# A second pass over all experts that ends three steps early, with paired table loads and gates grouped by 32 tokens

## The chip, the core and the metric

The kernel runs on one core of one Trainium2 chip. The metric is device time in microseconds (us). The kernel before takes 3031.58 us, the median of three runs (3030.74 to 3034.68). One further execution was profiled; it took 3024.6 us, of which 3022.8 lie between its first and its last instruction (the span).

The core has five instruction streams: TensorE (PE, with its weight loads PEld), VectorE (DVE), ScalarE (ACT), GpSimd (POOL) and SyncE (SP). SP issues nearly all plain DMAs, in program order, to one queue (q1 in the profile). POOL issues the indirect gathers to another (q0). Both queues are served by the same 16 DMA engines.

## What is computed

One layer of an encoder over 1024 tokens of width 1024. A token mixer (a convolution branch and an attention branch) comes first; the change does not touch it. Then comes a layer that retrieves single-neuron experts, 128 x 128 of them:

```
def block(xb):                                   # 128 tokens
    q = (xb @ w_q).reshape(128, 8, 2, 128)
    v1, i1 = top_k(q[:, :, 0] . keys_1, 16); v2, i2 = top_k(q[:, :, 1] . keys_2, 16)
    top_s, pos = top_k(all sums v1 + v2, 16);  idx = the experts of pos
    gate = softmax(top_s)
    act  = gelu(xb . expert_u[idx])              # per token and head, 16 experts
    return sum over (head, expert) of gate * act * expert_v[idx]
x = layer_norm(alpha * x + peer(x))
```

Each token thus uses 8 heads times 16 experts. An expert has a row of `expert_u` and a row of `expert_v`, 4 KB each.

## The kernel before

**Two ways to the same sum.** Of the eight blocks of 128 tokens, six go by gathers: for each block, head and pick, POOL gathers 128 rows of 8 KB (an expert's row of U and of V side by side in `uv`, 1 MB a gather). DVE forms the dot product with U's half (`dots`), ACT applies Gelu and the gate and writes a diagonal matrix (`expert_weights`), PE multiplies the diagonal with V's half into PSUM (`experts`). A *turn* is one head of one block, 16 gathers; it has eight *steps* of two gathers. There are 48 turns, 384 steps. The gathered rows stand in a ring of eight slots, so POOL can be four steps ahead; a slot is free when `experts` has used it.

The last two blocks (`DENSE`, 256 tokens) take no gathers. They run densely over all experts, and this *second pass* lies beside turns 32 to 47 of the first. It is counted here in steps from 0, at the start of turn 32. It has two stages:

- The U stage, steps 0 to 91 (`U_STEPS`). The U table comes transposed in 128 tiles of 512 KB. `u_tile` multiplies a tile with the 256 tokens on PE, `dense_act` applies Gelu, and the results go to DRAM in 16 chunks (`acts`). In steps 64 to 87 (`G_STEP0`, `G_STEPS`) 64 calls of `g_group` also spread the gates of four tokens each into a 128 x 128 table per token; ACT collects them in `g_out` and SP stores them (`spread`), one store for 16 tokens.
- The V stage, steps 92 to 127 (`V_STEPS` = 36). For every tile of V, ACT rounds it to a short format (`round_v`), DVE forms the rest (L2520), and PE makes three products for each of two blocks and two halves (`v_tile`, 12 matmuls). The weights are act times gate: SP loads both back (`load_act`, `load_g`), DVE multiplies (L2532), ACT rounds (`round_w`), DVE forms the rest (L2514). One such piece serves four tiles; there are 32.

**What sets the order.** Every engine's list is written out: for each step, `dots` and picks on DVE, `expert_weights` and then `dense` on ACT, `dense` and then `experts` on PE. Step s works on tiles `u_first(s)` to `u_first(s+1)`, spread evenly (1.39 a step in the U stage, 3.56 in the V stage). An engine that waits holds up all that stands behind it. SP's list is one sequence too: each load waits until its slot is free, and what is behind it waits as well.

**Slots.** U tiles have six slots, V tiles six for the raw tile and six for each rounded part. `load_u(n)` waits until tile n-6 is used, `load_v(n)` the same by `v_used`, `round_v(n)` too. The slabs that the first pass's queries need (head weights, `load_slab_late`) are loaded from the same list; slab 13 is the one that PE needs first in turn 32 (`queries_chunk`, L1197), ahead of that step's `u_tile` and `experts`.

**The end.** After step 127 the last gathered block is finished (`merge`, `y_out`, `finish`), then the two dense blocks one after the other (`dense_finish`), each with its sum, its norm and its store.

Of the kernel before, what the change touches and what calls it, by code (L numbers as in the profile page):

```python
# [195 lines left out]
V_STEPS = 36  # L196
U_STEPS = TURNS * STEPS - U0 - V_STEPS
# [4 lines left out]
GROUPS = DENSE * P // 4  # L202
USLOTS = 6
VSLOTS = 6
# [8 lines left out]
def g_first(o):  # L213
    return GROUPS * o // G_STEPS


def g_full(i):

    return G_STEP0 + next(o for o in range(1, G_STEPS + 1) if g_first(o) >= GROUPS // 16 * (i + 1))

# [21 lines left out]

def dense_head(k):
    return (1 + k // DENSE) % PH


def build(nc, xT_d, x_d, w_proj_d, w_v_d, w_mix_d, w_out_d, slabs_d, uv_d, ut_d, cols_d, bv_d,
          b_out_d, ln1_g_d, ln1_b_d, ln2_g_d, ln2_b_d, g_d, act_d, out_d):
    ctx = ExitStack()
    with ctx:  # L250
# [25 lines left out]
        v_hi_bytes = overlay("v_hi_bytes", 176, 184, F32R)  # L276
# [77 lines left out]
        def slab_halves(c):  # L354
# [42 lines left out]
        u_slot = [at(kib, KD, P) for kib in (80, 84, 88, 72, 76, 68)]  # L397
        v_raw = [at(kib, D) for kib in (168, 172, 64, 68, 72, 76)]
        v_lo_r = ([x_lo_bytes[:, i * D:(i + 1) * D] for i in (2, 3)]
                  + [x_hi_bytes[:, i * D:(i + 1) * D] for i in range(4)])  # L400
        v_hi_r = ([v_hi_bytes[:, i * D:(i + 1) * D] for i in range(2)]
                  + [wv_hi_bytes[:, i * D:(i + 1) * D] for i in (3, 0, 1, 2)])
# [4 lines left out]
        g_in = [at(16 + 8 * i, 16, CH * 16) for i in range(2)]  # L407
        g_out = [at(168 + 8 * i, NKEY, 16) for i in range(2)]
# [171 lines left out]
        u_in = [Again(xT_in[i], 32 if i < PAIRS else 16) for i in range(USLOTS)]  # L580
# [13 lines left out]
        v_in = [Again(wbranch_in[i], 32) for i in range(4)] + [Again(xT_in[i], 16) for i in (6, 7)]  # L594
# [4 lines left out]
        act_loaded = [Again(u_in[i].sem, u_in[i].spent + 16 * len(range(i, NT, USLOTS))) for i in range(4)]  # L599
# [46 lines left out]
        def _(sp_eng):  # L646
# [83 lines left out]

            def load_w_late(m):
# [91 lines left out]
            def load_u(n):  # L823

                if n == 0:
# [10 lines left out]
            def store_g(i):  # L836
                wait_again(sp_eng, g_read, 4 * (i + 1))
# [1930 lines left out]
```

## Time and profile before

| what | value |
|---|---|
| median of three runs | 3031.58 us |
| the profiled execution | 3024.6 us |
| its span | 3022.8 us |
| PE busy in the span | 2626.0 us (87%) |
| DVE, ACT, POOL busy | 2326.7, 1214.7, 968.8 us |
| moved by DMA | 1100.78 MB, mean 364 GB/s |
| gathers, queue q0 | 805.36 MB, 65.3% of the 16 engines' time |
| SP's loads and stores, queue q1 | 292.17 MB, 25.4% |
| mean granted clock of PE | 0.923 |

A busy share is an average over the span. The DMA engines are at or near full use from about 400 us to 2960 us, so the table alone does not say what a stage waits for; the stages have to be read one by one. Times in the rows below are counted from the start of the span. Turn 32 starts at about 1775 us, the gates' part (steps 64 to 87) covers about 2284 to 2508, and the first V product starts at 2545.89.

### The profile page before, as it was taken

How to read it: one execution, taken by the hardware profiler on the slowest of the kernel's cores; microseconds unless marked ns; L12 is line 12 of the kernel's file. 1: busy time of each engine (PE TensorE's matmuls, PEld its weight loads, DVE VectorE, ACT ScalarE, POOL GpSimd, SP SyncE). 2: the span in 40 equal slices, each digit the busy share in tenths (PEclk: the TensorE clock that was granted, in tenths of full speed). 3: DMA queues.
4: the chain of work that ended last, by engine and by line, in shares of the span. 5: the costliest groups of instructions: out<-in, count | busy, mean ns of one | idle time of the engine just before them, and what ended most of it. 6: DMA issues, size and time to landing. Idle time of an engine off the chain costs nothing. (4 is left out here: it accounts for less than half of the span.)

```text
span 3022.8 us, 53559 instructions
## 1 busy us (share of the span) xinstructions
PE 2626.0 (87%) x20618; PEld 1525.0 (50%) x20618; DVE 2326.7 (77%) x4874; ACT 1214.7 (40%) x3012; POOL 968.8 (32%) x888
## 2 busy tenths in 40 slices
PE   9899878777897777778889789999999997989987
PEld 7677433223333333323333346666676775666665
DVE  7965577999879899967767777677778876777766
ACT  3254143333345555444334333333334333444443
POOL 0000144444445555644343432222232222212220
PEclk9999999888996777779998999999999998999998
DMA  4113699999999999999999999999999999999994
GB/s 165 63 56 140 255 397 419 409 405 417 406 419 419 418 414 420 419 421 421 417 419 413 419 395 380 404 395 398 399 411 385 413 391 358 398 376 381 389 384 157
DMA packets 210631, 1100.78 MB, mean 364 GB/s; under 512 B 19925, under 2 KB 52821, under 8 KB 103898
## 3 DMA queue, kind: packets, MB, share of 16 engines
q0 software_dynamic: 110592, 805.36, 65.3%
q1 hardware_dynamic: 99802, 292.17, 25.4%
q8 instruction: 160, 2.62, 0.3%
q14 instruction: 77, 0.63, 0.1%
HBM read 1061.79 MB, written 35.65 MB: 363 GB/s over the span
## 5 line engine op out<-in xcount | busy, mean ns | idle before, releaser
L953 POOL DMA_INDIRECT arena_high<-uv_dram,idx_now x768 | 925.9, 1206 | 1654.0 <-PE ps L1236 1514.4
L2404 DVE SCALAR_TENSOR_TENSOR arena_high<-arena_low,arena_high 128x1024 f32<-128x1024 f32 x768 | 921.9, 1222 | 263.8 <-DMA arena_high<-uv_dram,idx_now 257.9
L1236 PE MATMUL ps<-arena_high 32*32 32x512 f32 x12288 | 493.5, 670 | 261.4 <-ACT arena_high L1793 258.4
L1474 PE MATMUL ps<-arena_low 128*128 128x256 f32 x2048 | 462.9, 382 | 0.0
L1474 PEld LDWEIGHTS ps<-arena_low 128*128 128x128 f32 x2048 | 384.0, 190 | 107.7 <-issue 45.9
L1784 ACT ACTIVATE gcol<-hcol 128x2 f32<-128x2 f32 x384 | 77.5, 202 | 835.1 <-DVE arena_high L2404 834.5
L1236 PEld LDWEIGHTS ps<-arena_high 32*32 32x32 f32 x12288 | 94.4, 107 | 460.6 <-ACT arena_high L1793 361.4
L1197 PE MATMUL ps<-arena_low 128*128 128x512 f32 (+1 forms) x512 | 240.4, 612 | 1.1 <-issue 1.1
L1793 ACT ACTIVATE arena_high<-arena_high,wcol 128x32 f32<-128x32 f32 x768 | 204.9, 314 | 12.5
L1786 ACT ACTIVATE wcol<-gcol,arena_high 128x1 f32<-128x1 f32 x768 | 184.2, 287 | 12.6
L1197 PEld LDWEIGHTS ps<-arena_low 128*128 128x128 f32 x512 | 97.7, 203 | 157.3 <-issue 144.0
L325 PE MATMUL ps<-x_lo_bytes,w_hi_bytes 128*128 128x512 f32 x432 | 172.2, 399 | 0.0
L324 PE MATMUL ps<-wv_hi_bytes,w_hi_bytes 128*128 128x512 f32 x336 | 138.8, 413 | 26.3 <-DVE x_hi_bytes L2520 25.8
L1935 ACT ACTIVATE arena_low<-ps 128x512 f32<-128x512 f32 x64 | 38.2, 597 | 304.1 <-PE ps L1474 304.1
L2520 DVE TENSOR_TENSOR x_hi_bytes<-arena_low,wv_hi_bytes 128x1024 fp32r<-128x1024 f32 x84 | 100.5, 1222 | 73.2 <-ACT wv_hi_bytes L1954 71.1
L325 PE MATMUL ps<-x_hi_bytes,w_hi_bytes 128*128 128x512 f32 x336 | 134.5, 400 | 0.0
L326 PE MATMUL ps<-wv_hi_bytes,w_lo_bytes 128*128 128x512 f32 x336 | 134.1, 399 | 0.0
L1371 PE MATMUL ps<-arena_low 128*128 128x512 f32 x256 | 126.9, 641 | 0.0
L1954 ACT ACTIVATE wv_hi_bytes<-arena_low 128x1024 fp32r<-128x1024 f32 x84 | 86.3, 1050 | 62.8 <-DMA arena_low<-uv_dram 62.7
L324 PE MATMUL ps<-x_hi_bytes,w_hi_bytes 128*128 128x512 f32 x256 | 103.6, 405 | 7.2 <-DVE x_lo_bytes L2090 7.2
L948 POOL CAST idx_now<-arena_high 128x8 uint32<-128x8 f32 x96 | 39.5, 412 | 208.4 <-DVE arena_high L2390 208.0
L326 PE MATMUL ps<-x_hi_bytes,w_bytes 128*128 128x512 f32 x256 | 100.7, 393 | 0.0
(264 smaller groups left out, 4082.1 us busy)
## 6 DMA issues: line engine op xcount, KB each, us to landing
arena_low<-ut_dram SPq DMA_DIRECT2D x128, 512.0 KB
arena_low<-uv_dram SPq DMA_DIRECT2D x84, 512.0 KB
arena_high<-uv_dram SPq DMA_DIRECT2D x44, 512.0 KB
spread_dram<-arena_high SPq DMA_DIRECT2D x16, 1024.0 KB
arena_low<-spread_dram SPq DMA_DIRECT2D x32, 512.0 KB
acts_dram<-arena_low SPq DMA_DIRECT2D x14, 1024.0 KB
arena_low<-acts_dram SPq DMA_DIRECT2D x28, 512.0 KB
arena_low<-slabs_dram SPq DMA_DIRECT2D x11, 1152.0 KB
```

The costliest lines, as they stand in the source:

```text
L324: nc.tensor.matmul(out, w_hi, x_hi, start=first, stop=False)
L325: nc.tensor.matmul(out, w_hi, x_lo, start=False, stop=False)
L326: return nc.tensor.matmul(out, w_lo, x_hi, start=False, stop=last)
L953: pool.indirect_dma_start(out=ring[:, s % RING, :], out_offset=None, in_=uv_d, in_offset=bass.IndirectOffsetOnAxis(ap=idx_now[:, s:s + 1], ...
L1197: last = nc.tensor.matmul(ps[:, q_half_bank(i, half), j0 * P:j1 * P], w[:, k, half, :], x1T[:, j0:j1, k, :], start=(k == 0), stop=(k == KD ...
L1236: last = nc.tensor.matmul(ps[out:out + QUAD, y_bank(t // PH) + turn, :], diag[rows, s % DIAGS, :], ring[rows, s % RING, cs], start=fresh, ...
L1371: last = nc.tensor.matmul(ps[:, 4 + g, :], w_mix_late[m % 2][:, o:o + P], xT_late[:, k, :], start=(k == 0), stop=(k == KD - 1))
L1474: last = nc.tensor.matmul(ps[:, 5 + n % 4 // 2, o:o + 2 * P], u_slot[n % USLOTS][:, k, :], x1T[:, BLK - DENSE:BLK, k, :], start=(k == 0), ...
L1786: last = nc.scalar.activation(wcol[:, s:s + 1], gcol[:, s:s + 1], ACT.Copy, scale=gates[:, t % (BLK * PH), s:s + 1])
L1793: nc.scalar.activation(diag[:, s % DIAGS, :], quad_eye, ACT.Copy, scale=wcol[:, s:s + 1]).then_inc(diag_ready, 1)
L2404: last = nc.vector.scalar_tensor_tensor(out=ring[:, s % RING, 0:D], in0=x1[c][:, j, :], scalar=1.0, in1=ring[:, s % RING, 0:D], op0=ALU.mu ...
L2520: nc.vector.tensor_tensor(v_lo_r[n % VSLOTS], v_raw[n % VSLOTS], v_hi_r[n % VSLOTS].bitcast(F32), ALU.subtract).then_inc(v_lo_done.sem, 1)
```

## The change

- **Steps.** `V_STEPS` goes from 36 to 31 and three steps (`TAIL`) are left free at the end, so `U_STEPS` goes from 92 to 94. The gates' part stays at steps 64 to 87. The V stage is steps 94 to 124, with 4.13 tiles a step. The dense blocks' sums and norms move from behind the last gathered block into steps 125 to 127, and that block is finished last, in two halves.
- **Pairs.** U and V are stored so that two tiles lie side by side in each partition. One DMA brings two tiles, 1 MB in pieces of 8 KB (before: 4 KB). V gets a table of its own, `vt`. U keeps six slots, as three pairs, now at 72 to 96; the third pair takes the place of the first pass's block 3 of `x1` and waits for `y_read`. V's raw tiles get eight slots (four pairs).
- **Gates in groups of 32 tokens** (`GT`): 8 groups instead of 16, stores of 2 MB (the odd groups' in two parts, each copied from PSUM by an activation of its own), and loads with pieces of 1 KB instead of 512 bytes.
- **Rounded parts.** The rounded part of V has four buffers (`VHI`) instead of six, the rest eight.

```diff
-V_STEPS = 36
-U_STEPS = TURNS * STEPS - U0 - V_STEPS
+TAIL = 3
+V_STEPS = 31
+U_STEPS = TURNS * STEPS - U0 - V_STEPS - TAIL
+GT = 32
+NGT = DENSE * P // GT
-VSLOTS = 6
+VSLOTS = 8
+VHI = 4
...
-        u_slot = [at(kib, KD, P) for kib in (80, 84, 88, 72, 76, 68)]
-        v_raw = [at(kib, D) for kib in (168, 172, 64, 68, 72, 76)]
+        u_slot = [at(kib, KD, P) for kib in (72, 76, 80, 84, 88, 92)]
+        u_pair = [at(kib, 2, D) for kib in (72, 80, 88)]
+        v_raw = [at(kib, D) for kib in (168, 172, 176, 180, 64, 68, 72, 76)]
+        v_pair = [at(kib, 2, D) for kib in (168, 176, 64, 72)]
...
-        g_in = [at(16 + 8 * i, 16, CH * 16) for i in range(2)]
-        g_out = [at(168 + 8 * i, NKEY, 16) for i in range(2)]
+        g_in = [at(16 + 8 * i, NGT, CH * GT) for i in range(2)]
+        g_out = [[(0, NKEY, at(168, NKEY, GT))],
+                 [(0, NKEY // 2, at(48, NKEY // 2, GT)), (NKEY // 2, NKEY, at(64, NKEY // 2, GT))]]
...
-            def load_u(n):
+            def load_u(m):
-                if n >= USLOTS:
-                    wait_again(sp_eng, u_used, n - USLOTS + 1)
-                sp_eng.dma_start(u_slot[n % USLOTS].rearrange("p a b -> p (a b)"), ut_d[n, :, :]).then_inc(u_in[n % USLOTS].sem, 16)
+                if m == USLOTS // 2 - 1:
+                    sp_eng.wait_ge(y_read, BLK)
+                if m >= USLOTS // 2:
+                    wait_again(sp_eng, u_used, 2 * m - USLOTS + 2)
+                sp_eng.dma_start(u_pair[m % (USLOTS // 2)], ut_d[m, :, :, :]).then_inc(u_in[m % (USLOTS // 2)].sem, 16)
...
-            def load_v(n):
+            def load_v(m):
-                if n >= VSLOTS:
-                    wait_again(sp_eng, v_used, n - VSLOTS + 1)
+                if m >= VSLOTS // 2:
+                    wait_again(sp_eng, v_used, 2 * m - VSLOTS + 2)
...
-                bs, e = slice(8 * part, 8 * part + 8), v_chunk(c) * CH * 16
+                bs, e = slice(part * NGT // 2, (part + 1) * NGT // 2), v_chunk(c) * CH * GT
...
             def round_v(n):
-                if n >= VSLOTS:
-                    wait_again(act, v_used, n - VSLOTS + 1)
+                    wait_again(act, v_used, n - VHI + 1)
-                nc.scalar.activation(v_hi_r[n % VSLOTS], v_raw[n % VSLOTS], ACT.Copy).then_inc(v_rounded.sem, 1)
+                nc.scalar.activation(v_hi_r[n % VHI], v_raw[n % VSLOTS], ACT.Copy).then_inc(v_rounded.sem, 1)
...
+                j = s - U_STEPS - V_STEPS
+                if 1 <= j <= DENSE:
+                    dense_norm(j - 1)
+                if 0 <= j < DENSE:
+                    dense_sums(j)
```

How the lists move is seen at three places. The first is SP's list at the start of the second pass: U's first loads (`ut`), then the two halves of slab 13. In brackets stand the semaphores that an instruction waits for; `z_done` counts the U tiles used, `y_read` the blocks summed. Before:

```order
L830 DMA arena_low<-ut_dram 128x1024 [waits wout_done,score_psum]
L830 DMA arena_low<-ut_dram 128x1024 x5
L720 DMA arena_low<-slabs_dram 128x1024 [waits q_psum]
L720 DMA arena_low<-slabs_dram 128x1280 [waits score_psum]
L830 DMA arena_low<-ut_dram 128x1024 [waits z_done] x3
```

Now:

```order
L848 DMA arena_low<-ut_dram 128x2048 [waits wout_done,score_psum]
L848 DMA arena_low<-ut_dram 128x2048
L848 DMA arena_low<-ut_dram 128x2048 [waits y_read]
L730 DMA arena_low<-slabs_dram 128x1024 [waits q_psum]
L730 DMA arena_low<-slabs_dram 128x1280 [waits score_psum]
L848 DMA arena_low<-ut_dram 128x2048 [waits z_done] x2
```

Slab 13 stands behind a load that waits for the sum of block 3, which is made in turn 32. Before, no load ahead of it waited for that.

The second place is SP's list where the V stage starts: the gates (`spread`), V's tiles (`uv`, now `vt`) and the acts; `mix_step` counts DVE's multiplications, `branch_done` the V tiles used. Before:

```order
L860 DMA arena_low<-spread_dram 128x8x128 [waits bv_in,wv_in]
L860 DMA arena_low<-spread_dram 128x8x128 x3
L849 DMA arena_high<-uv_dram 128x1024 [waits score_psum]
L849 DMA arena_high<-uv_dram 128x1024
L849 DMA arena_low<-uv_dram 128x1024
L849 DMA arena_low<-uv_dram 128x1024 [waits z_done] x2
L860 DMA arena_low<-spread_dram 128x8x128 [waits mix_step]
L849 DMA arena_low<-uv_dram 128x1024 [waits z_done]
L849 DMA arena_high<-uv_dram 128x1024 [waits branch_done] x2
```

Now:

```order
L879 DMA arena_low<-spread_dram 128x4x256 [waits bv_in,wv_in]
L879 DMA arena_low<-spread_dram 128x4x256 x3
L868 DMA arena_high<-vt_dram 128x2048 [waits score_psum]
L868 DMA arena_high<-vt_dram 128x2048
L868 DMA arena_low<-vt_dram 128x2048
L879 DMA arena_low<-spread_dram 128x4x256 [waits mix_step]
L868 DMA arena_low<-vt_dram 128x2048 [waits z_done]
L868 DMA arena_high<-vt_dram 128x2048 [waits branch_done]
L888 DMA arena_low<-acts_dram 128x1024 [waits branch_done,wout_in1,wout_in0]
```

The sequence is the same, with half as many loads of V, twice as wide, and gates in four runs of 256 values a partition instead of eight of 128.

The third place is the end of DVE's list. `hcol` rows are the dots of one step, x_lo and x_hi rows the rests of V tiles, the row with `ps` the sum of a block. Before, from the last step's dots on:

```order
L2404 SCALAR_TENSOR_TENSOR arena_high,hcol<-arena_low,arena_high 128x1024 x2
L2520 TENSOR_TENSOR x_lo_bytes<-arena_high,v_hi_bytes 128x1024 x2
L2413 SCALAR_TENSOR_TENSOR arena_high<-arena_low,ps 128x1024
L2261 BN_STATS stats<-arena_high 128x6 x2
L2263 BN_AGGR mv<-stats 128x2
L2267 SCALAR_TENSOR_TENSOR arena_high<-arena_high,mv 128x1024
L2271 RECIPROCAL rstd<-std 128x1
L2274 SCALAR_TENSOR_TENSOR arena_high<-arena_high,rstd 128x1024
L2432 SCALAR_TENSOR_TENSOR arena_low<-arena_low,ps 128x1024
```

Now, from the dots of step 125 to those of step 127:

```order
L2430 SCALAR_TENSOR_TENSOR arena_high,hcol<-arena_low,arena_high 128x1024 x2
L2462 SCALAR_TENSOR_TENSOR arena_low<-arena_low,ps 128x1024
L2287 BN_STATS stats<-arena_low 128x6 x2
L2289 BN_AGGR mv<-stats 128x2
L2430 SCALAR_TENSOR_TENSOR arena_high,hcol<-arena_low,arena_high 128x1024 x2
L2293 SCALAR_TENSOR_TENSOR arena_low<-arena_low,mv,arena_high 128x1024
L2297 RECIPROCAL rstd<-std 128x1
L2300 SCALAR_TENSOR_TENSOR arena_low<-arena_low,rstd,arena_high 128x1024
L2462 SCALAR_TENSOR_TENSOR arena_low<-arena_low,ps 128x1024
L2287 BN_STATS stats<-arena_low 128x6 x2
L2289 BN_AGGR mv<-stats 128x2
L2430 SCALAR_TENSOR_TENSOR arena_high,hcol<-arena_low,arena_high 128x1024 x2
```

The dense blocks' sums, which wait for the last V product, now stand ahead of the dots of the last two steps; behind these come the second block's norm and the last gathered block.

## Rows read from the trace of the kernel before

**Rows 1.** Stretches: busy PE, PEld, DVE, ACT, POOL (instructions); clock, DMA share, GB/s

```profile
1779.00:2284.00 505.00, 499.67 (x3854) 339.21 (x3853) 373.33 (x1084) 181.31 (x497) 142.01 (x144) 1.00 0.99 397
2284.00:2508.00 224.00, 207.87 (x1821) 165.50 (x1830) 189.74 (x517) 86.34 (x214) 52.93 (x54) 1.00 0.99 391
2546.00:2998.00 452.00, 414.35 (x2654) 302.81 (x2655) 329.97 (x437) 212.97 (x353) 90.62 (x74) 0.96 0.96 363
```

**Rows 2.** Waits in 2546 to 2998: us in total, times, longest

```profile
ACT wv_hi_bytes L1954 <- DMA arena_low<-uv_dram: 62.7, 29, 7.0
PE ps L324 <- DVE x_hi_bytes L2520: 25.8, 13, 4.0
```

**Rows 3.** DMA queues and issues in 2600 to 2900: packets, MB, share of 16 engines

```profile
q1 hardware_dynamic: 36723, 65.22, 60.0%
q0 software_dynamic: 6901, 50.24, 41.4%
...
arena_low<-spread_dram SPq DMA_DIRECT2D x20, 512.0 KB
```

**Rows 4.** DMA queue of SP in 1900 to 2050, in the U stage

```profile
q1 hardware_dynamic: 4918, 19.88, 33.3%
```

**Rows 5.** DMA queues in 1722 to 1742, with loads of U waiting

```profile
q0 software_dynamic: 763, 5.58, 67.3%
q1 hardware_dynamic: 764, 2.75, 34.3%
```

**Rows 6.** DMA queue of SP in 2519 to 2537, with loads of gates waiting

```profile
q1 hardware_dynamic: 3076, 1.55, 32.9%
```

**Rows 7.** Timeline of PE in the V stage: start, us, the experts' matmuls

```profile
2558.89 1.14 PE L1236 MATMUL ps<-arena_high 32*32 32x512 f32 x32
...
2571.06 1.14 PE L1236 MATMUL ps<-arena_high 32*32 32x512 f32 x32
...
2580.51 1.07 PE L1236 MATMUL ps<-arena_high 32*32 32x512 f32 x22
```

**Rows 8.** Chain that ended last, in the V stage: start, us, what

```profile
2891.57 2.30 DVE arena_high L2404 x4
...
2895.09 1.05 ACT wv_hi_bytes L1954
2896.16 1.24 DVE x_hi_bytes L2520
```

**Rows 9.** Timeline of PE at turn 32

```profile
1774.79 4.55 PE L1197 MATMUL ps<-arena_low 128*128 128x512 f32 x8
```

**Rows 10.** Timeline of SP at turn 32

```profile
1752.49 14.37 SPq L720 DMA_DIRECT2D arena_low<-slabs_dram  x2
```

**Rows 11.** Timeline of PE, last steps of the U stage; idle before, releaser

```profile
2515.69 1.14 PE L1236 MATMUL ps<-arena_high 32*32 32x512 f32 x32
...
2520.41 1.14 PE L1236 MATMUL ps<-arena_high 32*32 32x512 f32 x32
...
2542.43 2.02 PE L1236 MATMUL ps<-arena_high 32*32 32x512 f32 x32 [13.78 <-ACT arena_high L1793]
2545.89 0.77 PE L324 MATMUL ps<-v_hi_bytes,w_hi_bytes 128*128 128x512 f32 x1 [1.44 <-DVE x_lo_bytes L2520]
```

**Rows 12.** Timeline of DVE, same place

```profile
2537.55 1.23 DVE L2532 TENSOR_TENSOR arena_low<-arena_low 128x1024 f32<-128x1024 f32 x1 [24.94 <-DMA arena_low<-spread_dram]
```

**Rows 13.** Waits in 2284 to 2508

```profile
ACT arena_high L1944 <- DMA spread_dram<-arena_high: 23.4, 6, 7.7
```

**Rows 14.** Chain that ended last, at the end

```profile
2998.69 1.26 PE ps L1236 x32
...
3008.91 1.14 DVE arena_low L2432
...
3014.32 1.14 DVE arena_low L2432
...
3018.44 1.28 DVE arena_low L2274
```

More of the change, by code:

```diff
@@ L217, in g_full @@
 def g_full(i):
-    return G_STEP0 + next(o for o in range(1, G_STEPS + 1) if g_first(o) >= GROUPS // 16 * (i + 1))
+    return G_STEP0 + next(o for o in range(1, G_STEPS + 1) if g_first(o) >= GROUPS // NGT * (i + 1))
 def v_chunk(c):
@@ L579, in build @@
         slab_late_in = [Again(wgate_in[i], 16 * KD) for i in range(2)]
-        u_in = [Again(xT_in[i], 32 if i < PAIRS else 16) for i in range(USLOTS)]
+        u_in = [Again(xT_in[i], 32) for i in range(USLOTS // 2)]
         u_used = Again(z_done, 32)
@@ L593, in build @@
         g_stored = [Again(wv_in, 16), Again(bv_in, 16)]
-        v_in = [Again(wbranch_in[i], 32) for i in range(4)] + [Again(xT_in[i], 16) for i in (6, 7)]
+        v_in = [Again(wbranch_in[i], 32) for i in range(VSLOTS // 2)]
         v_rounded = Again(gates_done, 16)
@@ L598, in build @@
         g_loaded = [Again(wconv_in[i], 64) for i in range(2)]
-        act_loaded = [Again(u_in[i].sem, u_in[i].spent + 16 * len(range(i, NT, USLOTS))) for i in range(4)]
+        act_loaded = [Again(xT_in[i], 16) for i in range(4, 8)]
         w_mul = Again(mix_step, 8)
@@ L729, in store_out, with store_last @@
                 sp_eng.dma_start(out_d[row_of(pb):row_of(pb) + P, :], pre2).then_inc(stored, 16)
+            def store_last(half):
+                hs = slice(half * HALF, (half + 1) * HALF)
+                sp_eng.wait_ge(out_ready, NB + half)
+                sp_eng.dma_start(out_d[row_of(GB - 1):row_of(GB - 1) + P, hs], pre2[:, hs]).then_inc(stored, 16)
             def load_w_late(m):
@@ L872, in _ @@
             for n in range(NT):
-                load_u(n)
+                if n % 2 == 0:
+                    load_u(n // 2)
                 for i in range(LATE_SLAB + 2, len(SLABS)):
@@ L881, in _ @@
                     store_act(n // CH - 2)
-                for i in range(16):
+                for i in range(NGT):
                     if n == u_first(g_full(i)) + USLOTS:
@@ L887, in _ @@
                         store_out(pb)
-            for i in range(16):
+            for i in range(NGT):
                 if u_first(g_full(i)) + USLOTS >= NT:
@@ L896, in _ @@
                     load_act((n + 6) // 4)
-                c, o = divmod(n + 11, CH)
+                c, o = divmod(n + 10, CH)
                 if o in (0, 4) and 2 <= c < NT // CH:
                     load_g(c, o // 4)
-                load_v(n)
-            store_out(GB - 1)
+                if n % 2 == 0:
+                    load_v(n // 2)
             for j in range(DENSE):
-                sp_eng.wait_ge(out_ready, GB + 1 + j)
+                sp_eng.wait_ge(out_ready, GB + j)
                 sp_eng.dma_start(out_d[row_of(GB + j):row_of(GB + j) + P, :], dense_y[j]).then_inc(stored, 16)
-            sp_eng.wait_ge(stored, 16 * NB)
+            for half in range(2):
+                store_last(half)
+            sp_eng.wait_ge(stored, 16 * (NB + 1))
         @block.gpsimd
@@ L2071, in _ @@
             odd_out(GB - 1)
-            for pb in range(GB - 1, NB):
-                finish_std(pb)
+            finish_std(NB - 1)
         @block.vector
@@ L2705, in _ @@
                 finish(GB - 1, part)
-            for j in range(DENSE):
-                dense_finish(j)
 def kernel(x, w_in, b_in, conv_w_dw, conv_b_dw, conv_ln_g, conv_ln_b, conv_w_pw2, conv_b_pw2, sb_w_o,
@@ L2762 @@
     out = nc.dram_tensor("out_dram", (S, D), F32, kind="ExternalOutput").ap()
-    spread = nc.dram_tensor("spread_dram", (16, P, 16 * NKEY), F32).ap()
+    spread = nc.dram_tensor("spread_dram", (NGT, P, GT * NKEY), F32).ap()
     acts = nc.dram_tensor("acts_dram", (NT // CH, P, CH * DENSE * P), F32).ap()
```

93 lines of the change are left out of this document (54 added, 39 removed).

## The prediction

> **What bounds the kernel now.** I read the busy time by stretch first, because the page's averages hide stages. In the U stage PE works 499.67 of 505 us at full clock [rows 1]: PE is the bound there, and what delays PE is paid in full. In the gates' part PE still works 207.87 of 224 us. In the V stage it works 414.35 of 452 us at a clock of 0.96 [rows 1], so PE waits, and the waits say for what: ACT's rounding waits 62.7 us for V's loads and PE 25.8 us for the rests that DVE makes of them [rows 2]. The queues then tell why the loads are late: in the middle of that stage the two queues together take 101% of the 16 engines' time [rows 3]. The V stage is bound by DMA, the U stage by PE, and between the two lies a gap: PE stands still 13.78 us before the last experts of the U stage, because DVE's first multiplication waits 24.94 us for the gates' load [rows 11, 12].
>
> **What a piece costs.** From queue shares I get the price per MB (16 engines' us). Gathers in 8 KB pieces: 0.414 x 300 us / 50.24 MB = 2.47 [rows 3]. SP's queue in the U stage, mostly 4 KB pieces: 0.333 x 150 / 19.88 = 2.51 [rows 4]. In the V stage SP's queue takes 180 us for 65.22 MB; 20 gate loads of 0.524 MB are 10.5 MB in 512-byte pieces, the rest 4 KB at 2.51, which leaves 4.1 for the gates [rows 3]. A piece thus takes 34 ns at 512 bytes and 164 ns at 4 KB; on a straight line between them 1 KB takes 52 ns, or 3.2 per MB. For 8 KB I take 2.45, between the line's 2.39 and the gathers' 2.47.
> The Trainium skill ("DMA: Bandwidth & Descriptors", Specifications) says that pieces of 512 bytes or more already run at line rate. By it gates, 4 KB and 8 KB pieces would cost the same per byte and this part of the change would be worth nothing; the rows disagree, 4.1 against 2.51, and the measurement decides. What it would give is the first rival.
>
> **V stage.** Demand before: gathers of 36 steps, 75.5 MB x 2.47 = 186.5; V 67.1 x 2.51 = 168.4; acts 14.7 x 2.51 = 36.9; gates 16.8 x 4.1 = 68.8; sum 460.6 for a stage of 452, so DMA explains it whole. After: 31 steps, 65.0 x 2.47 = 160.6; V 67.1 x 2.45 = 164.4; acts 36.9; gates 16.8 x 3.2 = 53.7; sum 415.6, scaled by 452/460.6 it is 408. PE's floor: four tiles and the experts take 2571.06 - 2558.89 = 12.17 us, three 9.45 [rows 7], so 2.72 a tile and 1.29 a step; 128 x 2.72 + 31 x 1.29 = 388. DMA stays just ahead of PE as the bound; I take 411, a gain of 41. Bounds: 388 (PE alone, gain 64) and 427, if pieces cost what they cost and only five steps' gathers leave (10.5 MB x 2.47 = 26).
> The order of service helps too. With both queues full, the engines took 763 pieces of the gathers and 764 of U's, one for one, and so SP's queue got 2.75 of 8.34 MB [rows 5]; with gates waiting it got 1.55 MB in 18 us [rows 6]. With 8 KB pieces it gets half. Gathers have four steps to be late in, V tiles have not.
>
> **Start of the second pass.** Slab 13 was issued at 1752.49 [rows 10], before PE needed it at 1774.79 [rows 9]. Now it stands behind U's third pair, which waits for block 3's sum; that follows `merge`, at about 1776. The gathers are backlogged there (DVE waits for each), so the pair comes at half of 417 GB/s (1.05 MB, 5.0 us), then the slab's half in 4 KB pieces at a third (0.52 MB in 3.8), plus some 3 us to issue and land, my estimate. PE's first query moves from 1774.8 to 1788: +13, and as PE is the bound in the U stage nothing absorbs it. Queued behind the query are that step's U tile and experts, so POOL's ring stops too. Bounds +5 (1.57 MB at the full rate) and +17 (at a third, with a slower clock after).
>
> **Gap before the V stage.** U tiles are spread over 94 steps, not 92, so step 88 is reached with 119 tiles instead of 122. A step with one tile takes 2520.41 - 2515.69 = 4.72 [rows 11], less 1.29 is 3.43 a tile; three tiles fewer is 10 earlier. From step 88 on there are now nine tiles and six steps: 39 us. In the same time the last gates are stored (2 MB now, its store queued behind a pair that waits for tile 119, some 4 later than before) and loaded in 1 KB pieces (some 6 faster, twice the share of [rows 6]), so the multiplication comes about where PE needs it, and I allow 40 where before it took 43, from the experts of step 87 at about 2503 to 2545.89. Gain 3 + 10 = 13. Bounds 5 (the load as late as before) and 16 (the idle 13.78, the slow experts at 2.02 and the slow first tile all gone, less two steps of 1.29).
>
> **Gates' part.** ACT waited 23.4 us, six times, for a store to free its buffer [rows 13]. Buffers are twice as large, so a store has three steps to land instead of one and a half; but PE's idle time there is 16 us in all, and most of it sits in the exchange with DVE. Half the groups pay a second activation on ACT, which is idle most of that time [rows 1]. I take a gain of 4; bounds 16 and -5.
>
> **Tail.** Before, the last experts start at 2998.69 and DVE ends at 3019.7; the store brings the span to 3022.8, 24.1 in all [rows 14]. One dense block takes 5.4 (3008.91 to 3014.32) [rows 14]. After the last V product, DVE now has to do a sum and its statistics (2.7), dots (2.3 [rows 8]), a norm and the second sum (5.4), and dots, 13; ACT's weights with the reloads of its function tables between Gelu and square root add some 2.6 (estimate, 0 to 5; no row shows that order); then come the experts and the gathered block's end, 10.2 from 2998.69 to 3008.91, and the store, 3.1. That is 29 instead of 24: +5 (bounds 0 and +10). The saving from finishing dense blocks early is not in the tail but in the denser V stage.
>
> **Elsewhere.** U's 8 KB pieces save DMA time in a stage that PE bounds: nothing. The first 31 turns keep their order.
>
> **Sum.** +13 - 13 - 4 - 41 + 5 = -40. Against the profiled execution that is 3024.6 - 40 = 2984.6. It lies 7 below the median of 3031.58, so the forecast is **2991.6 us**.
>
> **Rivals.**
> - *Pieces are worth nothing* (the page's rule, as a mechanism here: the queue's time goes by bytes). V stage 427 (-25), the gap closes by 10, the rest as above: -17, 3014.6. For it: bytes dominate every row. Against it: 4.1 against 2.51 per MB. 0.17.
> - *PE takes over everywhere.* If 8 KB pieces end the lateness of V and the stores no longer stop ACT, the V stage falls to 388 and the gates' part gives 12: 13 - 16 - 12 - 64 + 5 = -74, 2957.6. Against it: the DMA sum is 408. 0.10.
> - *Four rounded buffers make a chain that is longer than a step* (slower). With four, ACT rounds a tile only when the one four before is used. In a step the chain runs: rounding 1.05, rest 1.24 [rows 8], the multiplication 1.23 [rows 12], dots 2.3, picks up to 1.9 (estimate), the weights' rest 1.24 and the next rest 1.24: 10.2 us, while PE has two tiles, experts and two tiles, 12.2. It decides nothing until it is 2 us longer, and loses the gain of 40 when a step takes 411/31 + 40/31 = 14.6, that is if pairs land 4.4 us late in every step. At 5 us late, 31 x (15.2 - 13.3) = 59 is lost: +19, 3050. A pair of 1 MB lands later than a tile of 512 KB, which speaks for it; eight raw slots instead of six speak against. 0.08.
> - *The wait on block 3 and the tail cost twice what I take*, with the other terms at their lower bounds: 17 - 5 - 25 + 10 = about -3, no change. 0.04.
>
> **How the numbers follow.** The forecast has 0.61, with a range of its own from 2974 to 3009. A measurement here can tell 0.2% (6 us) from no change. Faster: 0.61 + 0.17 + 0.10 = 0.88; same 0.04; slower 0.08. The range reaches into both faster rivals and leaves out the slower one and half of PE's floor: 2960 to 3016.
>
> **What would show it.** Slab 13's first query about 13 us after `merge`, with PE idle; no idle time over 5 us between the last U tile and the first V product; the V stage at 405 to 417 us in 31 steps, with SP's queue under 2.6 us per MB; ACT's waits for stores under 10 us; 29 us from the last V product to the end. Wrong would be: a V stage over 427 with V's loads landed early (then it is the chain), PE with no wait at slab 13, or a share of DMA well under 100% while PE waits.

## The result, and the profile after

The changed kernel takes 3007.92 us, the median of five runs (3003.39 to 3016.92); the kernel before took 3031.49 beside it. The ratio is 0.9938 (95% interval 0.9921 to 0.9954), that is 14 to 24 us faster. The forecast was 40 us faster, so the direction was right and the size was not. A second comparison, in the experiments below, gave 0.9941 (0.9917 to 0.9965).

The profiled execution took 3014.1 us, with a span of 3012.3, above its median, as before's 3024.6 was below its own. So its span is only 10.5 shorter. A second profiled execution of the same kernel has a span of 2998.7. Both are read below, the second as "again".

Stage by stage, from PE's timeline (us; the start is the experts of the first step of turn 32, the V stage runs from the first to the last V product):

| stretch | before | after | again | forecast of the change | measured |
|---|---|---|---|---|---|
| start of turn 32's experts | 1782.7 | 1797.0 | 1791.5 | +13 | +14.3, +8.8 |
| from there to the experts of step 87 | 720.1 | 709.9 | 710.5 | -14 (10 for tiles, 4 for the gates' part) | -10.1, -9.6 |
| from there to the first V product | 43.1 | 58.9 | 58.7 | -3 | **+15.8, +15.6** |
| V stage | 452.4 | 416.6 | 408.3 | -41 | -35.8, -44.1 |
| from the last V product to the end | 24.5 | 29.8 | 29.8 | +5 | +5.4, +5.4 |
| sum | | | | -40 | -10.5, -24.0 |

Each column adds up to its span, within rounding. Four of the terms came out near the forecast; the gap before the V stage is 19 us off in both executions. The 5.5 us between the start's +14.3 and +8.8 lie ahead of turn 32, where the two executions of the changed kernel already differ.

At the start of the second pass, PE's timeline (start, us, what; in brackets the idle time before it and what ended it) answers to [rows 9]:

```profile
1768.92 3.81 PE L1277 MATMUL ps<-arena_high 32*32 32x512 f32 x24 [1.32 <-ACT arena_high L1828]
1787.07 6.57 PE L1219 MATMUL ps<-arena_low 128*128 128x512 f32 x8 [14.34 <-DMA arena_low<-slabs_dram]
...
1797.02 1.14 PE L1258 MATMUL ps<-arena_high 32*32 32x512 f32 x32
```

SP's timeline there answers to [rows 10]: the slab is issued 22 us later than before, behind U's third pair.

```profile
1774.04 0.33 SPq L848 DMA_DIRECT2D arena_low<-ut_dram  x1
1774.42 0.91 SPq L730 DMA_DIRECT2D arena_low<-slabs_dram  x2
```

And the DMA view of 1789 to 1799 (packets and mean rate) shows what such a wait costs beyond PE's idle time:

```profile
DMA packets 0, 0.00 MB, mean 0 GB/s; under 512 B 0, under 2 KB 0, under 8 KB 0
```

For 10 us nothing moves at all: the ring is full, and SP's next load, issued at 1805.27, waits for U tiles to be used. POOL's timeline has the ring's wait for PE:

```profile
1798.98 0.95 POOL L975 DMA_INDIRECT arena_high<-uv_dram,idx_now  x1 [27.92 <-PE ps L1258]
```

At the border of U and V stage, PE's timeline answers to [rows 11]:

```profile
2506.95 1.14 PE L1258 MATMUL ps<-arena_high 32*32 32x512 f32 x32
...
2562.88 2.02 PE L1258 MATMUL ps<-arena_high 32*32 32x512 f32 x32 [17.16 <-ACT arena_high L1815]
2565.82 0.77 PE L332 MATMUL ps<-wv_hi_bytes,w_hi_bytes 128*128 128x512 f32 x1 [0.93 <-DVE x_lo_bytes L2554]
```

The idle time of 13.78 is not gone; it is 17.16. DVE's timeline names the same cause as in [rows 12], the gates' load:

```profile
2558.00 1.23 DVE L2566 TENSOR_TENSOR arena_low<-arena_low 128x1024 f32<-128x1024 f32 x1 [21.86 <-DMA arena_low<-spread_dram]
```

SP's timeline shows the order of the transfers: the last gate store (L857), U's last pair (L848), the gate loads (L879), V's first pair (L868).

```profile
2512.15 0.91 SPq L857 DMA_DIRECT2D spread_dram<-arena_low  x2
2519.95 0.33 SPq L848 DMA_DIRECT2D arena_low<-ut_dram  x1
2530.95 12.07 SPq L879 DMA_DIRECT2D arena_low<-spread_dram  x4
2543.07 10.12 SPq L868 DMA_DIRECT2D arena_high<-vt_dram  x1
```

The stretches answer to [rows 1] (busy PE, PEld, DVE, ACT, POOL; clock, DMA share, GB/s): U stage, gates' part, the gap, V stage.

```profile
1797.00:2294.00 497.00, 491.07 (x3827) 331.39 (x3842) 355.64 (x1028) 179.81 (x492) 140.37 (x144) 0.99 0.99 396
2294.00:2515.00 221.00, 206.40 (x1792) 164.53 (x1760) 191.13 (x523) 90.55 (x251) 54.08 (x54) 1.00 0.97 392
2515.00:2566.00 51.00, 32.91 (x306) 22.53 (x306) 16.39 (x34) 12.96 (x31) 10.27 (x12) 0.85 1.01 411
2566.00:2983.00 417.00, 398.58 (x2512) 297.91 (x2528) 319.00 (x412) 206.63 (x330) 85.90 (x69) 0.97 0.96 381
```

In the gap the DMA engines are full (1.01) while PE is idle a third of the time. They were full there before, too, in a shorter stretch:

```profile
2508.00:2546.00 38.00, 22.78 (x209) 15.84 (x177) 11.69 (x24) 8.39 (x21) 7.50 (x8) 0.80 1.02 374
```

That is 51 us x 411 GB/s = 21 MB now against 14 MB before.

In the V stage PE's idle time fell from 38 us to 18. Its queues in 2600 to 2900 answer to [rows 3]:

```profile
q1 hardware_dynamic: 21375, 70.92, 60.7%
q0 software_dynamic: 6381, 46.48, 37.8%
```

SP's queue pays 0.607 x 300 / 70.92 = 2.57 us per MB, where it paid 2.76.

The chain at the end answers to [rows 14]:

```profile
2982.60 0.24 PE ps L334
2982.87 1.23 DVE arena_low L2462
...
2996.80 2.20 PE ps L1258 x32
...
3000.09 4.07 PE ps L1277 x24
...
3008.40 0.75 DVE arena_high L2300
```

### The profile page after: what moved, and what is told of

Read it like the earlier page. It is cut to its first block and busy times, and to the rows that moved or that the text cites. A ratio compares the mean times of both kernels' runs of the same rounds, so it can differ in the third digit from the quotient of the medians.

```text
span 3012.3 us, 53462 instructions
## 1 busy us (share of the span) xinstructions
PE 2616.7 (87%) x20618; PEld 1518.2 (50%) x20618; DVE 2327.7 (77%) x4875; ACT 1223.7 (41%) x3048; POOL 971.8 (32%) x888
## 3 DMA queue, kind: packets, MB, share of 16 engines
q1 hardware_dynamic: 64554, 292.16, 24.5%
## 5 line engine op out<-in xcount | busy, mean ns | idle before, releaser
L1219 PE MATMUL ps<-arena_low 128*128 128x512 f32 (+1 forms) x512 | 242.0, 616 | 14.3 <-DMA arena_low<-slabs_dram 14.3
L332 PE MATMUL ps<-wv_hi_bytes,w_hi_bytes 128*128 128x512 f32 x512 | 207.6, 406 | 19.4 <-DVE v_lo_bytes L2554 13.1
L334 PE MATMUL ps<-wv_hi_bytes,w_lo_bytes 128*128 128x512 f32 x512 | 202.3, 395 | 0.0
L333 PE MATMUL ps<-x_lo_bytes,w_hi_bytes 128*128 128x512 f32 x384 | 152.0, 396 | 0.0
L332 PEld LDWEIGHTS ps<-wv_hi_bytes,w_hi_bytes 128*128 128x128 f32 x512 | 98.2, 192 | 70.4 <-issue 30.7
L332 PE MATMUL ps<-x_hi_bytes,w_hi_bytes 128*128 128x512 f32 x256 | 103.9, 406 | 7.2 <-DVE x_lo_bytes L2116 7.1
L334 PEld LDWEIGHTS ps<-wv_hi_bytes,w_lo_bytes 128*128 128x128 f32 x512 | 97.9, 191 | 21.2
L2554 DVE TENSOR_TENSOR x_hi_bytes<-arena_low,wv_hi_bytes 128x1024 fp32r<-128x1024 f32 x64 | 76.4, 1223 | 39.0 <-ACT wv_hi_bytes L1978 38.5
```

The source lines that it names most:

```text
L332: nc.tensor.matmul(out, w_hi, x_hi, start=first, stop=False)
L333: nc.tensor.matmul(out, w_hi, x_lo, start=False, stop=False)
L334: return nc.tensor.matmul(out, w_lo, x_hi, start=False, stop=last)
L1219: last = nc.tensor.matmul(ps[:, q_half_bank(i, half), j0 * P:j1 * P], w[:, k, half, :], x1T[:, j0:j1, k, :], start=(k == 0), stop=(k == KD ...
```

## Experiments

All ratios are to the kernel before, run beside it on the same chip, with 95% intervals. "The gap" in this section is counted from the experts of step 88, as the expectations do: 38.4 us before, 50.7 after (50.5 again).

### Slab 13 ahead of U's third pair

```diff
-                    if n == (USLOTS - 1 if s0 < 0 else u_first(s0 + 2) + USLOTS):
+                    if n == (USLOTS // 2 if s0 < 0 else u_first(s0 + 2) + USLOTS):
```
(and the same for the second half)

> The changed kernel with slab 13 loaded ahead of U's third pair. Its profile shows PE idle 14.34 us before slab 13's first query (1772.7 to 1787.07), and the U stage after it is bound by PE. Theory A (nothing absorbs the late slab): the idle time goes, the first query comes at about 1773, and all that follows is 14 us earlier: 13 to 15 us faster than the changed kernel, ratio to the kernel before about 0.989. Rival B (the time is given back at the next place that DMA bounds, the gates' load and the V stage): the query comes at 1773 too, but the first V product moves by less than 7 us and the total by 0 to 7.

0.9907 (0.9891 to 0.9924), 2997.19 us. PE's timeline:

```profile
1771.07 2.30 PE L1277 MATMUL ps<-arena_high 32*32 32x512 f32 x24 [1.33 <-ACT arena_high L1828]
1773.31 3.70 PE L1219 MATMUL ps<-arena_low 128*128 128x512 f32 x8
...
1780.39 1.14 PE L1258 MATMUL ps<-arena_high 32*32 32x512 f32 x32
```

The idle 14.34 are gone, and so is the slow start (6.57 us for the eight matmuls, now 3.70). Gap and V stage are as in the changed kernel (50.5 and 416.4), and the first V product comes 11 to 16 us earlier, where B allowed 7: nothing gives the idle time back, as theory A has it. The size of the gain in the total is less sure than that: by the ratios it is 0.0031 x 3029 = 9 us (the two intervals leave -1 to 19), by the profiles 3.0 to 16.6, where A said 13 to 15.

### Gates earlier and ahead of the last pair, in two versions

```diff
-G_STEPS = 24
+G_STEPS = 20
...
+                if n == NT - 2:
+                    for part in range(2):
+                        load_g(0, part)
                 if n % 2 == 0:
                     load_u(n // 2)
```

> The changed kernel with the gates made in 20 steps instead of 24 and the first chunk's two gate loads ahead of U's last pair in SP's list. In the changed kernel PE is idle 17.2 us before the last experts of the U stage, since DVE's first multiplication waits 21.9 us for gates that land at 2557. Theory A (the seam is late because the gates' load stands behind the stores and the last pair and is served one piece for one gather piece, 1 MB in 21 us): the multiplication comes at about 2537 with no wait. By the same rule the second chunk's gates, still ahead of V's first pair, take another 21 us, so V's first pair, which landed at 2563, lands no more than some 5 us earlier; the first V product comes at 2560 to 2566 and the total falls by 0 to 6 us. Rival B (the seam waits for the first chunk's gates alone): the first V product comes at about 2548 and the total falls by 15 to 19.

0.9997 (0.9987 to 1.0008). The second version also loads the second chunk's gates behind V's second pair.

> As the run before, and the second chunk's gate loads behind V's second pair. Theory A (place in the queue, one piece for one piece): V's first pair lands at about 2541 to 2545, the first V product comes at 2547 to 2550 instead of 2565.8, PE's idle time there is under 5 us, and the total is 14 to 19 us below the changed kernel (ratio to the kernel before about 0.988). Rival B (the queues are full in any order, and V's first tiles are late by the bytes that are asked for at the seam): the first V product stays past 2558 and the gain is under 8.

1.0002 (0.9992 to 1.0012). All forecasts of both runs missed: by the ratios they are 18 and 19 us slower than the changed kernel. Steps 64 to 87 grew from 221.4 to 233.3 us, and what was won for the gates was lost to U. Both runs change two things, the steps for the gates and the order of the loads, and do not tell them apart. PE's timeline of the second version:

```profile
2552.13 1.14 PE L1261 MATMUL ps<-arena_high 32*32 32x512 f32 x32
2565.51 8.52 PE L1499 MATMUL ps<-arena_low 128*128 128x256 f32 x32 [12.23 <-DMA arena_low<-ut_dram]
```

PE now waits for U's last pair, which stands behind the gates. In these two orders, as in the changed kernel's own, whatever stands second in SP's queue is late: several transfers are due here at once.

### Groups of 16 tokens

```diff
-GT = 32
+GT = 16
```

> The changed kernel with gates in groups of 16 tokens again, so that gate loads have pieces of 512 bytes instead of 1 KB; all else as changed. By the pieces' times in the two traces (512 bytes 27 to 31 ns, 1 KB 46 to 50) the V stage's gates cost 16 engines 61 us instead of 54 in 20 loads' worth, that is some 8 us of DMA in all. Theory A (pieces served one for one: twice as many pieces take twice as many turns): V's loads are later in every step and the V stage grows by 8 to 25 us, while the gap before it hardly changes (0 to +6), since there the load ends when the gathers run dry. Rival B (pieces of this size are worth nothing): all stages within 4 us of the changed kernel.

1.0148 (1.0129 to 1.0167), 59 us above the changed kernel's median, and in none of the places that the theories named. The V stage took 417.2 and the gap 51.4, as with groups of 32; the size of the gates' pieces makes no difference there that shows beside the 8 us between two executions of the changed kernel. The gates' part took 272.4 instead of 221.4. Its waits (us in total, times, longest):

```profile
ACT arena_high L1967 <- DMA spread_dram<-arena_high: 84.0, 6, 20.4
...
PE ps L1509 <- ACT arena_high L1967: 40.3, 5, 11.8
```

In the changed kernel ACT waits for no store there (23.4 us before, [rows 13]). My reading, which no run splits further: a load of a pair waits until two tiles are used, so a store that stands behind it in SP's list waits longer than behind single tiles, and the larger groups are what gives it the time.

### Border between U and V stage

Of the changed kernel, of the kernel before, and of the changed kernel with the slab ahead:

```diff
-V_STEPS = 31
+V_STEPS = 28
```

> The changed kernel with 28 V steps instead of 31, so 97 U steps; the gates still fill steps 64 to 87. Theory A (what lies between step 88 and the first V product, 50.7 us in the changed kernel, is a chain of transfers of fixed length: last gate store, gate load, V's first pair; and the V stage is bound by PE, so it does not need its gathers spread over 31 steps): PE now has 12 tiles and 9 steps to do meanwhile, 12 x 3.43 + 9 x 1.29 = 52.8 us, and its idle 17 us there go. Step 88 comes some 10 us earlier (116 tiles done instead of 119), the seam takes 53 to 56, the V stage 408 to 416: 12 to 18 us faster than the changed kernel. Rival B (the seam's transfers wait for gathers, and more steps ahead of it mean more gathers in the queue): the idle time stays over 10 us and the total falls by less than 6.

0.9957 (0.9942 to 0.9971): no gain over the changed kernel, B. The gap grew from 50.7 to 76.3. PE was idle 6.10 us for the gates, and then, new, 12.96 for V's first pair, which stands behind them:

```profile
2560.40 2.02 PE L1258 MATMUL ps<-arena_high 32*32 32x512 f32 x32 [6.10 <-ACT arena_high L1815]
2575.38 0.77 PE L332 MATMUL ps<-wv_hi_bytes,w_hi_bytes 128*128 128x512 f32 x1 [12.96 <-DVE x_lo_bytes L2554]
```

```diff
-V_STEPS = 36
+V_STEPS = 31
```

> The kernel before with 31 V steps instead of 36 and nothing else (97 U steps, single tiles in 4 KB pieces, gates of 16 tokens in 512-byte pieces, no steps free at the end). Theory A (the sum of the DMA demand bounds the V stage, and pieces count, as predicted): the V stage takes about 427 us, 452 less the gathers of five steps. Rival B (pieces count for little, steps for all; the V stage follows PE with some lateness of V's loads): 412 to 420, as in the changed kernel. By both the idle 14 us before the V stage goes, since 9 steps lie between the gates and it, and the end stays as before; so A gives 35 to 42 us less than the kernel before (ratio about 0.987), B 45 to 52 (0.984), both below the changed kernel's 0.9938.

0.9969 (0.9956 to 0.9981). The V stage took 431.0 us where A said 427: five steps' gathers are worth 21 us there. But the total is only 9 us lower, where both theories had 35 or more, since the first V product comes 13 us later: the gap took 71.4, with the loads and pieces of the kernel before.

> The changed kernel with slab 13 ahead of U's third pair and 28 V steps. Theory A (two separate stretches in which PE stands idle, 14 us at the start of the second pass and 17 before the V stage): the two gains add up, 26 to 34 us below the changed kernel, ratio to the kernel before 0.983 to 0.985. Rival B (what one frees, the other loses, since DMA is near full in both): less than 20 below.

0.9897 (0.9877 to 0.9918), 2996.74 us: B. The two gains don't add.

> The changed kernel with slab 13 ahead of U's third pair and 33 V steps instead of 31 (92 U steps, as in the kernel before). With the slab ahead, 31 V steps gave 2997 us and 28 gave 2997. Theory C (formed from those runs: from turn 32 to the last V product the DMA engines are the bound, 97 to 100% busy, so where the border between U and V stage lies changes only where PE waits): the first V product comes 10 to 16 us earlier than with 31 steps, the V stage is as much longer, and the total stays within 5 us of 2997 (ratio 0.989 to 0.992). Rival A (PE's idle time before the V stage is a loss of its own, to be won by steps): with fewer steps to hide the chain of stores and loads, PE idles longer and the total rises by 8 or more. Rival D (the gathers ahead of the border are what makes the gates late): the total falls by 8 or more.

With 33 V steps 0.9881 (0.9852 to 0.9911), 2990.14 us. The first V product came 6.6 us earlier than with 31 steps (C said 10 to 16), the V stage stayed at 416.0, and the total fell by 7, more than C's 5 and less than D's 8. Of the 6.6 us, 3.0 were already there at the start of turn 32.

This run shows what lengthened the gap. It has 92 U steps, as the kernel before, and all else as with the slab alone. Its gap is 38.6 us: 38.4 before, 50.5 with 94 U steps. The gates' load takes 19.7 us from issue to multiplication (19.4 before, 26.9 with 94):

```profile
2515.38 11.90 SPq L879 DMA_DIRECT2D arena_low<-spread_dram  x4
2535.07 1.23 DVE L2566 TENSOR_TENSOR arena_low<-arena_low 128x1024 f32<-128x1024 f32 x1 [24.24 <-DMA arena_low<-spread_dram]
```

So the two steps moved in front of the border lengthened the gap by 12 us, and 1 KB pieces, pairs and 2 MB stores together took nothing off it. Most of those 12 us are moved and not lost: steps 0 to 63 are 8.4 shorter with the 94 steps. From the start of turn 32's experts to the first V product the two steps cost 3.7 us (769.1 against 765.4).

Over 28, 31 and 33 V steps the total with the slab ahead runs 2997, 2997, 2990: the border's place decides little, and that PE can hide the gap behind more steps is refuted. The runs with 31 and 28 stand beside other runs than the one with 33, and their intervals overlap with its own.

### Four rounded buffers in the kernel before

```diff
-                if n >= VSLOTS:
-                    wait_again(act, v_used, n - VSLOTS + 1)
-                nc.scalar.activation(v_hi_r[n % VSLOTS], ...)
+                if n >= 4:
+                    wait_again(act, v_used, n - 4 + 1)
+                nc.scalar.activation(v_hi_r[n % 4], ...)
```

> The kernel before with four of its six buffers for the rounded part of V used (ACT rounds tile n when tile n-4 is used instead of n-6). Theory A (the chain of rounding, rest and products is shorter than a step, so two buffers fewer cost nothing): the V stage stays at 452 and the total within 5 us of before. Rival B (the slack of two tiles covers late loads): the V stage grows by 10 to 30 us.

1.0005 (0.9992 to 1.0017): A. The V stage took 456.5 in its profile, not the 10 to 30 us more of B. The chain does not bind in the kernel before; against it in the changed kernel speaks the V stage itself, 416.6.

### Second chunk's gates behind V's second pair (with the slab ahead)

```diff
+                if n == 2:
+                    for part in range(2):
+                        load_g(1, part)
```

> The changed kernel with slab 13 ahead of U's third pair, and the second chunk's gate loads (1 MB in 1 KB pieces) behind V's second pair in SP's list. Theory C (DMA bounds the whole stretch): the first V product comes 3 to 10 us earlier, since 1 MB less stands ahead of V's first pair, and the last V product does not move: the total stays within 4 us of the run with the slab alone (2997). Rival A (the time lost before the V stage is lost for good): the total falls by as much as the first V product, 5 to 10.

0.9882 (0.9853 to 0.9910), 2990.32 us, 7 below the slab alone. C's bound of 4 is passed, but not clear of noise: the two intervals overlap, and 3.4 us of the difference were already there at the start of turn 32. The gap is 49.8, hardly shorter; the V stage is 411.5, 5 shorter, within what it varies by.

### The changed kernel again, and with 4 KB pieces

> The changed kernel once more, unaltered, beside the others of this call. The profiled execution took 3014.1 us and the median of five was 3007.9, so its own trace shows a longer execution than the median. If the stretch before the V stage is what differs between executions, its 50.7 us come out some 5 us shorter here; if nothing of the order differs, the stages agree within 3 us each and the ratio to the kernel before is 0.992 to 0.995.

0.9941 (0.9917 to 0.9965). The ratio is as expected; that all stages agree within 3 us is not. Gap and gates' part are the same to 0.2 us; what differs is the V stage, 408.3 instead of 416.6, and the first half, 5.5 earlier.

```diff
-                sp_eng.dma_start(u_pair[m % (USLOTS // 2)], ut_d[m, :, :, :])...
+                for i in range(2):
+                    sp_eng.dma_start(u_pair[m % (USLOTS // 2)][:, i, :], ut_d[m, :, i, :])...
```
(and the same for V)

> The changed kernel with each pair of U and V loaded by two DMAs of one tile each, in 4 KB pieces; slots, waits and order as changed. By the two traces a 4 KB piece of V takes 170 ns and an 8 KB piece 316 (U: 166 and 325), so V's 128 tiles cost (2 x 170 - 316) x 8192 / 16 = 12 us of DMA time more and U's 4. Theory C (one stretch bound by DMA from turn 32 to the last V product): 12 to 20 us slower than the changed kernel. Rival E (pieces are worth nothing, the gain came from steps and slots): within 4 us. Rival F (as predicted, the V stage alone is bound by DMA and the U stage by PE): the V stage grows by 12 or more, the U stage by nothing; C has both grow, U's part by the 4.

0.9963 (0.9948 to 0.9979), 3017.09 us: 7 to 10 slower than the changed kernel by ratio and median, less than C's 12 and more than E's 4; the intervals of the ratios overlap. The V stage took 420.2 (4 to 12 more), the U stage 496.8, no more: F's division, with a smaller price in V. The run also has two DMAs for each pair, so the price is that of smaller pieces and more DMAs together.

### Three quarters of the first gates left out

```diff
+                rows = slice(0, 32 if c < 2 else P)
-                sp_eng.dma_start(g_in[c % 2][:, bs, :], src)...
+                sp_eng.dma_start(g_in[c % 2][rows, bs, :], src[rows, :, :])...
```

> The changed kernel with the gate loads of the first two chunks cut to 32 of the 128 partitions: three quarters of these two chunks' gates are left out (1.6 of 2.1 MB). Nothing else moves. In the changed kernel the first chunk's load took 27 us from issue (2530.95) to the multiplication it releases (2557.97), and PE idled 17 us. Theory G (the gates' load, served one 1 KB piece for one 8 KB piece of the gathers, is what sets the end of the gap; the step of the prediction that took it some 6 us shorter than before's 19 was wrong): the multiplication comes 14 to 18 us earlier, V's first pair, no longer behind 2048 small pieces, too, the first V product comes 12 to 18 us sooner after step 88 (34 to 38 us instead of 50.6), and the total falls by 8 to 16. Theory C (the whole stretch is bound by the DMA engines' time): the 1.6 MB left out are 1536 pieces of 48 ns on 16 engines, 4.6 us; the total falls by 3 to 6, whatever the gap does. Rival U (the last U pair and V's first pair set it): 0 to 3 in both.

0.9911 (0.9886 to 0.9936), 3000.49 us. DVE's first multiplication:

```profile
2540.04 1.23 DVE L2567 TENSOR_TENSOR arena_low<-arena_low 128x1024 f32<-128x1024 f32 x1 [5.79 <-DMA arena_low<-spread_dram]
```

From the experts of step 88 it comes 15.8 us sooner than in the changed kernel, as G said. The gap is 41.0, 9.7 shorter, since PE then waits 7.91 us for V's first pair; so the first V product misses the 12 to 18 us of G.

```profile
2553.99 0.77 PE L332 MATMUL ps<-wv_hi_bytes,w_hi_bytes 128*128 128x512 f32 x1 [7.91 <-DVE x_lo_bytes L2555]
```

The total is 7 to 8 us lower by median and ratio: at the lower edge of G's 8 to 16 and above C's 6. The load sets the multiplication; V's pair behind it sets the rest.

### The best of these together

Slab ahead, 33 V steps, second chunk's gates late:

> The changed kernel with slab 13 ahead of U's third pair, 33 V steps, and the second chunk's gate loads behind V's second pair. The two edits gave 2990.1 and 2990.3 beside 2997.2 with the slab alone. If the two act on the same idle time before the V stage (theory G), they add little: 2986 to 2991, ratio to the kernel before 0.986 to 0.989. If they are separate, 2981 to 2985.

0.9876 (0.9843 to 0.9909), 2986.78 us. That lies in G's range (the two edits act on the same time), but less than 2 us above the other theory's, with runs from 2982 to 2997, so it does not decide between them. It beats both kernels, by 21 us the changed one's median; it can't be told from the two with one edit (2990).

## Why the forecast missed

**The step that failed** is the gap: "loaded in 1 KB pieces (some 6 faster ...), so the multiplication comes about where PE needs it, and I allow 40 where before it took 43". It took 58.9. By the chain of transfers (before, after): from step 87 to the issue of the last store 0.7 and 5.2 us (forecast: some 4 later, right); from there to the issue of the gates' load 14.6 and 18.8; from there to the multiplication 19.4 and 27.1, where some 13 was forecast; from there to the first V product 8.3 and 7.8. So the load's time is the term that was mis-sized, by 14 us; another 4 are the time from the store to the load's issue, whose growth the forecast put at nothing.

The rate of the load did double. The DMA views of the kernel before in 2522 to 2532, and of the changed one in 2538 to 2550, with gates in SP's queue:

```profile
q0 software_dynamic: 515, 3.79, 91.9%
q1 hardware_dynamic: 526, 0.27, 9.5%
```

```profile
q0 software_dynamic: 592, 4.33, 87.3%
q1 hardware_dynamic: 593, 0.59, 14.6%
```

One piece for one piece in both: 27 GB/s of gates with 512 bytes, 49 with 1 KB. The Trainium skill ("DMA: Bandwidth & Descriptors", Queues, rings and completion order) says that a DMA engine takes turns between its queues, a packet of descriptors at a time; the equal counts agree with the turns. Nor did the price of a piece fail: by the shares above it took 29 and 47 ns, where the prediction had 34 and 52. But it was not this rate that ended the load before. There, in 2532 to 2538:

```profile
q1 hardware_dynamic: 2914, 1.47, 93.6%
q0 software_dynamic: 52, 0.29, 12.0%
```

PE stood still, the ring was full, the gathers had run out, and most of the gates came in these 6 us. The first multiplication needs the first chunk of gates, half of the four loads. By the records of single packets, some 1250 of its 2048 pieces came after 2532.5, when the gathers ran out, the last at 2535.0. The window of [rows 6], 2519 to 2537, holds both parts; the forecast read it as one rate and took a load in pieces of twice the size to be faster by 6 us. In the changed kernel the first chunk's 1024 pieces came from 2534.4 to 2555.1, with gathers beside them until about 2555: at 49 GB/s its 1.05 MB take 21 us. The load also has U's last pair ahead of it in the queue (issued at 2519.95; before, U's last tile was issued ahead of the last store), and gathers of two more steps beside it.

The run with a quarter of these gates shows that this load sets the multiplication: without the rest the gap is 9.7 us shorter, of the 12 by which it grew. The run with 33 V steps shows what made the load late: with 92 U steps the gap is 38.6, as before, and the load takes 19.7. So "some 6 faster" came to nothing at equal steps, and the two added steps, which were to fill PE's wait, lengthened it. That they do so by their gathers, and not by the later store, is read from the counts; no run held the gathers back. The missing piece was a sum of DMA demand for this stretch, like the one made for the V stage: the engines were full there before and after (1.02 and 1.01).

**What held.** The start: idle 14.34 for 13, and nothing absorbs it, since not only PE but the DMA engines stood still. The tail: 29.8 for 29, partly by luck. ACT's weights take 1.4 us of the chain instead of 2.6, and from the last experts to the end it is 15.5 instead of 13.3, because PE, after 5.51 us idle, runs there at a granted clock of 0.50 (1.00 before): 2.20 us for the experts that took 1.26 before. The V stage: 416.6 and 408.3 for 411, with five steps worth 21 in the kernel before (26 forecast). Its reason held less well: DMA was to stay the bound just ahead of PE's floor of 388, but many steps now follow each other at 12.17 us, four tiles and the experts [rows 7], and 512-byte gates in place of 1 KB left the stage at 417.2. With the slab ahead, 33, 31 and 28 V steps took 416.0, 416.4 and 407.1, where by the sum two steps' gathers are 10 us and three 16. It looks like PE's stage with some late pairs, among them waits of 5.0 and 5.6 us of PE; that the good size came by this other way is luck as well. The PE timeline:

```profile
2591.70 1.14 PE L1258 MATMUL ps<-arena_high 32*32 32x512 f32 x32
2603.87 1.14 PE L1258 MATMUL ps<-arena_high 32*32 32x512 f32 x32
2616.05 1.14 PE L1258 MATMUL ps<-arena_high 32*32 32x512 f32 x32
```

**Pieces and rivals.** 8 KB pieces of U and V, with half as many DMAs, are worth some 7 to 10 us in all, and without them the V stage was 4 to 12 longer; that speaks against the rival "pieces are worth nothing". The gates' pieces left the V stage where it was. The median lies nearest to that rival's 3014.6, but not for its reason: it has the V stage at 427 and the gap 10 us shorter. Its sum also has a slip: 13 - 10 - 4 - 25 + 5 is -21 and not -17, so 3010.6. The gates' part: 4 forecast, 1.4 measured; with the pairs and groups of 16 it took 51 us more.

**Open.** The total of the run with fewer gates lies between the two theories, so how much of the 12 us of the gap an order of loads could give back is not settled; beyond the slab, the best version took 7 to 10 off. Why the V stage differs by 8 us between two executions of one kernel was not tried.

## What to carry to other kernels

In this kernel a load's rate depended on what else was in the queues while it ran: before pricing it from a window, see whether the other queue was full then, and whether it was when the load ended. Make the sum of DMA demand also for the short stretch between two stages, where stores, reloads and first loads meet; work moved in front of it did not hide it here, where it brought its own gathers. To see what moved a stretch, run the changed kernel with the old number of steps. A change of load size can also change how long the in-order list is held: here the pairs needed the larger groups of gates behind them.

## What was not expected of the hardware

- After standing idle, PE ran at the lower of its two clock levels (1.2 GHz, of 1.2 and 2.4). After 14.34 us of idle time the granted clock was 0.54 from 1787.1 to 1793.4, and the eight matmuls of a query took 6.57 us; with the slab ahead, without the idle time, it was 1.00 and they took 3.70. After 17.16 us it was 0.50 from 2562.9 to 2571.0 and the V products took 0.63 us each, then 1.00 and 0.39. Each of these two waits cost about 3 us more than its length.
- With the list of SP and the ring of POOL both waiting for PE, the DMA engines moved 0 packets for 10 us, just ahead of a stretch (1797 to 2983) in which they are 98% busy.
